# Streaming a layer's weights in 4 MB loads instead of 1 MB loads

## What was changed

Units are loaded by a list of loads, each with a first unit and a count: 0 to 3 alone, 4 to 151 in fours, 152 and 153 as a pair, 154 and 155 alone. The last unit is still brought in four parts. In HBM the four units of a load lie interleaved, so that a partition's 32 KB are contiguous, and they land in four neighbouring slots of the ring, which keeps its eight slots. A load is issued when all the units that held its slots are used and when the load that many units back has landed: the unit that is waited for is the last of the load less four, or less twice the count. Whoever uses a unit waits for the whole load that it is in; there is one semaphore for each first slot.

```diff
@@ -76,9 +76,21 @@
 UNITS += [("wide", n) for n in range(sum(kind == "wide" for kind, _ in UNITS), W_END * STEPS)]
 OUT_UNITS = STEPS
 RING = 8
-IN_FLIGHT = 3
+IN_FLIGHT = 4
+LOAD_PLAN = ((4, 1), (152, 4), (154, 2), (156, 1))
 W_SLOTS = 2
 UNIT_ELEMS = DEEP_KT * NB
+
+LOADS = []
+for _until, _count in LOAD_PLAN:
+    LOADS += [(u, _count) for u in range(sum(c for _, c in LOADS), _until, _count)]
+assert sum(c for _, c in LOADS) == len(UNITS)
+LANDED = {}
+_loads_of_slot = [0] * RING
+for _first, _count in LOADS:
+    _loads_of_slot[_first % RING] += 1
+    for _i in range(_count):
+        LANDED[_first + _i] = (_first % RING, 16 * _loads_of_slot[_first % RING])
 
 
 T_IDENT, T_DIST, T_SLOPE, T_ZETA = 0, P, 2 * P, 2 * P + LH
@@ -295,22 +307,30 @@
 
         block = ctx.enter_context(nc.Block())
 
+        def wait_landed(engine, u):
+
+            slot, count = LANDED[u]
+            engine.wait_ge(raw_loaded[slot], count)
+
         @block.sync
         def _(sp):
-            def load_unit(u):
-
-                if u >= RING:
-                    kind, n = UNITS[u - RING]
+            def load_units(u, count):
+
+                for v in range(max(u, RING), u + count):
+                    kind, n = UNITS[v - RING]
                     if kind == "wide":
                         sp.wait_ge(wide_done, n + 1)
                     else:
                         sp.wait_ge(deep_lo, 2 * (n + 1))
-                if u >= IN_FLIGHT:
-                    landed = u - IN_FLIGHT
-                    sp.wait_ge(raw_loaded[landed % RING], 16 * (landed // RING + 1))
-                src = stream[u] if u < len(UNITS) - OUT_UNITS else w_out[u - (len(UNITS) - OUT_UNITS)]
+                landed = u + count - 1 - max(IN_FLIGHT, 2 * count)
+                if landed >= 0:
+                    wait_landed(sp, landed)
+                flat, start = (stream, u) if u < len(UNITS) - OUT_UNITS else (w_out, u - (len(UNITS) - OUT_UNITS))
+                src = flat[start * P:(start + count) * P, :].rearrange("(p c) e -> p (c e)", c=count)
+                slots = slice(u % RING, u % RING + count)
                 if u < LAST:
-                    sp.dma_start(w_raw[:, u % RING, :], src).then_inc(raw_loaded[u % RING], 16)
+                    dst = w_raw[:, slots, :].rearrange("p c e -> p (c e)")
+                    sp.dma_start(dst, src).then_inc(raw_loaded[u % RING], 16)
                     return
 
                 for k in range(OUT_KT):
@@ -323,14 +343,14 @@
             sp.dma_start(tab[:, :], tables).then_inc(tab_loaded, 16)
             sp.dma_start(vec[:, :], vectors).then_inc(vec_loaded, 16)
             sp.dma_start(x_s[:, 1, halves[1]], x[P:SEQ, halves[1]]).then_inc(x_loaded[1], 16)
-            for u in range(DEEP_UNITS):
-                load_unit(u)
+            for first, count in LOADS[:DEEP_UNITS]:
+                load_units(first, count)
             sp.dma_start(x_s[:, 0, :], x[0:P, :]).then_inc(x_loaded[2], 16)
-            for u in range(DEEP_UNITS, len(UNITS)):
-                load_unit(u)
-                if u == Q_T_AT:
+            for first, count in LOADS[DEEP_UNITS:]:
+                load_units(first, count)
+                if first <= Q_T_AT < first + count:
                     sp.dma_start(decay_s[OWN, :], decay).then_inc(decay_loaded, 16)
-                if u == GR_T_AT[0]:
+                if first <= GR_T_AT[0] < first + count:
                     sp.dma_start(res[:, :], x_own).then_inc(res_loaded, 16)
 
             for part in range(OUT_PARTS):
...
-                pe.wait_ge(raw_loaded[u % RING], 16 * (u // RING + 1))
+                wait_landed(pe, u)
...
@@ -1000,13 +1020,26 @@
         w = w_in[:, col:col + NB].reshape(DEEP_UNITS, DEEP_KT, P, NB)
         deep.append(w.transpose(0, 2, 1, 3).reshape(DEEP_UNITS, P, UNIT_ELEMS))
     by_kind = {"wide": np.concatenate(wide), "deep": np.concatenate(deep)}
-    return np.stack([by_kind[kind][n] for kind, n in UNITS[:-OUT_UNITS]])
+    return by_load(np.stack([by_kind[kind][n] for kind, n in UNITS[:-OUT_UNITS]]), 0)
+
+
+def by_load(units, first_unit):
+
+    import numpy as np
+
+    rows = []
+    for first, count in LOADS:
+        if first_unit <= first < first_unit + len(units):
+            load = units[first - first_unit:first - first_unit + count]
+            rows.append(load.transpose(1, 0, 2).reshape(count * P, UNIT_ELEMS))
+    return np.concatenate(rows)
 
 
 def out_stream(w_out, half):
 
     w = w_out[:, half * HALF:(half + 1) * HALF].reshape(2, OUT_STEPS, 2, P, 2, OUT_PARTS, OUT_NB)
-    return w.transpose(5, 1, 3, 0, 2, 4, 6).reshape(OUT_UNITS, P, UNIT_ELEMS)
+    units = w.transpose(5, 1, 3, 0, 2, 4, 6).reshape(OUT_UNITS, P, UNIT_ELEMS)
+    return by_load(units, len(UNITS) - OUT_UNITS)
 
 
 def build_program(bacc):
```

More of the change, by code:

```diff
@@ L353, in split_hi @@
                 u = UNITS.index(("deep", n))
-                act.wait_ge(raw_loaded[u % RING], 16 * (u // RING + 1))
+                wait_landed(act, u)
                 for e in range(2):
@@ L1018, in build_program @@
     x, x_own = given("x", (SEQ, D)), given("x_own", (P, NB))
-    stream = given("stream", (len(UNITS) - OUT_UNITS, P, UNIT_ELEMS))
-    w_out = given("w_out", (OUT_UNITS, P, UNIT_ELEMS))
+    stream = given("stream", ((len(UNITS) - OUT_UNITS) * P, UNIT_ELEMS))
+    w_out = given("w_out", (OUT_UNITS * P, UNIT_ELEMS))
     vectors, tables, decay = given("vectors", (P, V_COLS)), given("tables", (P, T_COLS)), given("decay", (CHUNK, RET_COLS))
```

## The computation

```python
h = rmsnorm(x, norm_w)
aq, ak, av, az, rq, rk, rv, rz, ga, gr = split_cols(h @ w_in)
o_a = window_attention(aq, ak, av, q_norm_w, k_norm_w, sinks)   # 32 heads, 4 KV heads, chunks of 64
o_r = retention(rq, rk, rv, gn_w)                               # 8 heads, chunkwise, decayed
y_a = (o_a * silu(az)) @ w_br_attn
y_r = (o_r * silu(rz)) @ w_br_ret
out = x + (sigmoid(ga) * y_a + sigmoid(gr) * y_r) @ w_out
```

## The kernel as it stood

| | us |
|---|---|
| time, median of 3 runs | 513.11 (511.83 to 514.22) |
| the profiled execution | 512.31 |
| its span, slowest core | 510.5 (cores 503.4 to 510.5) |
| TensorE busy | 393.6 (77%) |
| VectorE busy | 96.3 (19%) |
| ScalarE busy | 72.2 (14%) |
| chain that ended last, DMA's share | 96% |
| SyncE's queue waiting for a stream load to land | 394.6 |

### Profiler output for the unedited kernel

The page is one execution under the profiler, slowest core; times in us unless marked ns, Lnnn a source line. Parts: engine busy times, 40 slices in busy tenths (PEclk is TensorE's granted clock), DMA queues, the critical chain, the costliest instruction groups (busy, mean ns, idle before and its releaser), DMA issues.

```text
span 510.5 us, 4617 instructions; the slowest of 8 cores (503.4 to 510.5 us)
## 1 busy us (share of the span) xinstructions
PE 393.6 (77%) x1944; PEld 181.6 (36%) x1944; DVE 96.3 (19%) x175; ACT 72.2 (14%) x116; POOL 1.4 (0%) x6
## 2 busy tenths in 40 slices
PE   2589759799967969594978999887986666666665
PEld 2353234454514333241625544332333333111143
DVE  1554411450112210101003501110100020301000
ACT  1541210362011110101003211010010000000000
POOL 0000000000000000000000000000000000000000
PEclk9989979999998989899798999999999999999999
DMA  8999999999999999999999999999999999999996
GB/s 190 333 333 335 332 332 331 321 319 335 335 337 322 316 333 342 336 340 337 338 319 334 340 334 336 341 335 329 325 338 334 340 331 343 335 331 336 337 340 214
DMA packets 24212, 166.80 MB, mean 327 GB/s; under 512 B 2880, under 2 KB 3264, under 8 KB 4224
## 3 DMA queue, kind: packets, MB, share of 16 engines
q1 hardware_dynamic: 24128, 166.52, 98.4%
q0 software_dynamic: 64, 0.00, 0.0%
HBM read 166.24 MB, written 0.26 MB: 326 GB/s over the span
## 4 chain that ended last, share of the span: by engine, by line
DMA 96%; PE 2%; SPq 1%; issue 1%; DVE 0%; ACT 0%; DVEq 0%
DMA w_raw<-stream 90%; DMA w_raw<-w_out 6%; PE wide_acc L842 1%; PE deep_acc L775 0%; PE deep_acc L777 0%; PE deep_acc L776 0%; PE wide_acc L823 0%; DVE w_lo L488 0%; ACT w_hi L359 0%; SPq L310 0%; SPq L313 0%; SPq L325 0%; DVE out_s L739 0%; SPq L324 0%; SPq L323 0%
## 5 line engine op out<-in xcount | busy, mean ns | idle before, releaser
L823 PE MATMUL wide_acc<-w_raw,hT_own 128*64 128x512 f32 x704 | 162.7, 600 | 19.7 <-DMA w_raw<-stream 19.6
L823 PEld LDWEIGHTS wide_acc<-w_raw,hT_own 128*64 128x64 f32 x704 | 45.9, 136 | 116.0 <-issue 79.0
L775 PE MATMUL deep_acc<-w_hi,hT_hi 128*128 128x512 f32 x80 | 38.7, 484 | 31.8 <-DVE w_lo L488 31.8
L488 DVE TENSOR_TENSOR w_lo<-w_raw,w_hi 128x1024 fp32r<-128x1024 f32 x24 | 28.5, 1223 | 133.6 <-ACT w_hi L359 133.4
L818 PE MATMUL wide_acc<-w_raw,uT 128*64 128x256 f32 x256 | 31.2, 385 | 18.6 <-DMA w_raw<-stream 18.6
L823 PE MATMUL wide_acc<-w_raw,grT 128*64 128x512 f32 x128 | 31.0, 604 | 17.9 <-DMA w_raw<-stream 17.9
L776 PE MATMUL deep_acc<-w_lo,hT_hi 128*128 128x512 f32 x80 | 37.3, 466 | 0.0
L777 PE MATMUL deep_acc<-w_hi,hT_lo 128*128 128x512 f32 x80 | 37.3, 466 | 0.0
L823 PE MATMUL wide_acc<-w_raw,gaT 128*64 128x512 f32 x128 | 31.0, 605 | 7.5 <-DMA w_raw<-stream 7.3
L359 ACT ACTIVATE w_hi<-w_raw 128x1024 fp32r<-128x1024 f32 x24 | 24.3, 1050 | 75.0 <-DMA w_raw<-stream 70.5
L775 PEld LDWEIGHTS deep_acc<-w_hi,hT_hi 128*128 128x128 f32 x80 | 18.7, 233 | 44.9 <-DVE w_lo L488 22.5
(11 more groups left out here) (123 smaller groups left out, 196.1 us busy)
## 6 DMA issues: line engine op xcount, KB each, us to landing
w_raw<-stream SPq DMA_DIRECT2D x148, 1024.0 KB, 9.4
w_raw<-w_out SPq DMA_DIRECT2D x7, 1024.0 KB, 9.3
x_s<-x SPq DMA_DIRECT2D x2, 512.0 KB, 6.6
x_s<-x SPq DMA_DIRECT2D x1, 1024.0 KB, 11.6
w_raw<-w_out SPq DMA_DIRECT2D x4, 256.0 KB, 7.3
res<-x_own SPq DMA_DIRECT2D x1, 256.0 KB, 9.5
out<-out_s SPq DMA_DIRECT2D x2, 128.0 KB, 4.5
tab<-tables SPq DMA_DIRECT2D x1, 146.0 KB, 4.3
```

The costliest lines, as they stand in the source:

```text
L488: nc.vector.tensor_tensor(w_lo[:, s % W_SLOTS].rearrange("p k n -> p (k n)"), w_raw[:, u % RING, e * WIDE_KT * NB:(e + 1) * WIDE_KT * NB], ...
L775: nc.tensor.matmul(dst, hT_hi[:, kt, toks], hi, start=(kt == 0), stop=False)
L823: ins = nc.tensor.matmul(acc[a * CHUNK:(a + 1) * CHUNK, :], own_cols(pair, kt), w[:, k, a, :], start=first, stop=last)
```

## Expected

The weight stream, at 333 GB/s without a pause, was taken to bound the kernel, and the change to remove TensorE's slack. Losses of 36, 5, 17 and 3 us sum to 61, less up to 15: 560 us predicted, range 530 to 585.

## Timing with the edit

The edit cost 9.6% of the run time.

The changed kernel took 562.75 us, median of 9 runs (557.99 to 563.46), against 512.67 us for the kernel before, measured again beside it. The ratio is 1.0961, with a 95% interval of 1.0933 to 1.0989. It is slower by 50.1 us, and it moves the same 166 MB. A tenth execution took 567.0 us with the cores of one die slower at a lower granted clock, and such executions are left out of every ratio with an interval, but not out of the medians of the experiments.

What follows compares the result with a forecast made beforehand.

Steps and rivals of the forecast that it cites:

- The main cause: Weight stream with two 4 MB slots: stays full only if TensorE finishes a group within about 9 us of its landing.
- Deep units and attention: Six groups with a deep unit first to third lose about 6 us each, 36 us; attention steps add some 5 us.
- uT steps: Stretch with uT products: TensorE busy 12 us per group, period 15 instead of 12.6 us over seven groups, 17 us lost.
- Wide units alone: Groups of four wide units: use takes 7.3 us, within the about 9 us at hand, so no loss.
- The end: End of the kernel: its first pair waits for the last 4 MB load, adding 3 us.
- A higher rate with longer rows: Weight stream: longer rows might raise its rate, up to 15 us set against the loss, which no row shows.

Runs made afterwards that it cites:

- the kernel before with less work: The kernel before the change, with two of every three deep and uT matmuls left out, all loads and waits kept: 504.02 us, ratio 0.9995.
- the changed kernel with less matmul work: The changed kernel with two of every three deep and uT matmuls left out, all loads and waits kept: 541.88 us, ratio 1.0736.

## Looking back

### Why the prediction was right, and which of its terms were mis-sized

The prediction said 560 us (530 to 585) and slower with a chance of 0.91; the kernel took 562.75 us. The mechanism held, and several sizes did not.

**The main cause, as forecast.** The change turns eight separate slots of 1 MB into two slots of four units (a group is the four units of one load). A slot's cycle is then strictly serial: 14.4 to 22.6 us from issue to landing (16.5 in the median, and longest where the other slot's load is still under way), then the use of all four units, mostly 7 to 17 us from the landing, then the next issue. Two such slots keep up with a stream of 12.6 us per group only if load and use together stay under 25.2 us. The runs show it. With pairs in the same eight units of SBUF, four slots of 2 MB, the kernel took 1.0066 times the time before; with groups of four that are issued together but land one by one it took 1.012 times; with the change it takes 1.096 times. Where filler matmuls made the use of groups longer still, it took 1.185 times. The load queue of the changed kernel waits 392.6 us for wide units to be used, where it had waited 394.6 us for landings.

**Deep units and attention, forecast 36 + 5 us.** The step was that each group with a deep unit in its first three places overruns the slack by 6 us, and that the attention steps add 5. Measured between the landings of units 15 and 83: 35.2 us on the slowest core, 26.0 us in the mean. The two parts were not separated. A group with a deep unit first was used in 16.2 us (reckoned 15.2). With two thirds of the deep and uT matmuls left out this stretch lost 12.1 us instead of 26.0, so their length is on the path.

**uT steps, forecast 17 us.** This term was mis-sized the most. Measured between units 83 and 115: 7.7 us on that core, 10.1 us in the mean. The reckoned step was a period of 15 us per group, got by adding the fixed time of a transfer to 12 us of use. The period is half of load plus use, (14.4 + 12.9) / 2 = 13.7 us: the two slots overlap, and the fixed time counts once for two groups. With the forecast's own terms that would be (12.6 + 3 + 12) / 2 = 13.8 us and some 8 us for seven groups.

**Wide units alone, forecast 0 us.** Measured 4.0 us between units 115 and 151 (3.8 in the mean). The step was that four wide units take 7.3 us, less than the 9 us at hand, so that nothing is lost. In that stretch a group was used up 9.3 us after its landing in the mean of the cores, and its load took 17.1 us: 26.4 us for two groups, over the 25.2. The clock is likely a part of the 2 us between 7.3 and 9.3. The first unit after a long wait took 3.68 us instead of 1.94, as TensorE then ran at 1.2 GHz instead of 2.4 (granted clock 0.50 from 342 to 344 us, after 5.35 us of idling). The Trainium skill says in "TensorE: Matmul & The Clock Gate", Part 1, that this is a gate which throttles by default and which activity releases; the trace agrees, with 3.68 us for those first eight matmuls and 3.65 us for the next sixteen of the kind, which follow work. No run kept the clock up in this stretch, so its share there is argued and not shown. Over the whole kernel the granted clock of the slowest core fell from 0.970 to 0.872, and TensorE's busy time rose by 22 us, which bounds what the clock can have cost. It is a consequence more than the cause. With filler matmuls that brought the first units of the uT groups back to full clock, that stretch regained 2.5 of 10 us, and with pairs of units TensorE was busy for 413.2 us, nearly the 415.7 us of the changed kernel, while the kernel took only 1.0066 times the time before.

**The end, forecast 3 us.** From the landing of unit 151 to the end of the span 20.5 us passed on the slowest core, where it had been 15.7: 4.8 us.

**A higher rate with longer rows, up to 15 us set against the loss.** The rate while the DMA engines worked is the mean rate over their busy share: 327 / 0.984 = 332 GB/s before, 297 / 0.869 = 342 GB/s after, 3% more. With rows of 16 KB and a full stream it was 331 / 0.980 = 338 GB/s, the same as 332 / 0.983 = 338 GB/s of the kernel before with less work on the same chip, so 16 KB rows bring nothing. With rows of 32 KB the changed kernel with less matmul work had 309 / 0.894 = 346 GB/s on that chip, 2% more. Whether these 2 to 3% come from the 32 KB rows or from the stretches in which other cores' streams stand still was not separated. "HBM Reference" of the Trainium skill, Specifications (TRN2), says that the two cores of a domain share its bandwidth and that a core alone measures well above its share. The slices of 375 to 399 GB/s agree with that, though no run here stopped one core's stream on purpose.

So 41 + 17 + 3 - 15 = 46 us was forecast. On the slowest core of the profiled executions it was 35.2 + 7.7 + 4.0 + 4.8 us, less 1.0 us before unit 15, which is 50.7 us. These stretches hold whatever the rate gave back, so the credit of 15 us has no measured term of its own. That the total came within 3 us is in part luck: the terms for the deep units and above all for the uT steps were too large, the wide units were missing, and the credit, which no row had shown, made up for it.

### What to carry to other kernels

In these runs the number of slots mattered more than the bytes in flight: with two slots and use that starts only when the whole slot has landed, the period is (load + use) / 2, load counted from issue to landing. Before merging loads, compare that with the stream's own time for a slot at the stage with the longest use, not with the average. Where 8 KB rows already fill the stream, as here, a larger transfer has little to win: rows of 16 KB gave nothing, rows of 32 KB at most 2 to 3% of rate. If units must be released in groups, let each part have its own landing: that cost 1.2% here and not 9.6%.

### What was not expected of the hardware

In the changed kernel one core of each pair 0 and 1, 2 and 3, 4 and 5, 6 and 7 loses much more than the other, though all eight run the same work. Between the landings of units 15 and 83 cores 0, 3, 5 and 6 took 245.5 to 250.3 us, cores 1, 2, 4 and 7 took 231.0 to 236.2 us. On another chip the same kernel gave 241.5 to 251.6 us for cores 0, 2, 5 and 7 and 228.3 to 233.5 us for the others: again one of each pair, not always the same one. Before the change all eight lay between 212.9 and 216.2 us. The spans follow (slower cores 553.9 to 561.3 us, the others 544.8 to 549.5 us). The metric is the slowest core, so this adds to the loss: 35 us in that stretch on the slowest core, 26 us in the mean. What fixes which core falls behind was not tried.

TensorE's granted clock had a third value beside 1 and 0.5. In the profiled executions on the other chips it was 0.812 for stretches of up to some 160 us, and matmuls far from any idle stretch then took 4.4 us by sixteen instead of 3.6. It came to cores 0 and 1, 2 and 3, 4 and 5 or 6 and 7 together, sometimes to several such pairs: in the kernel before with less work to cores 0 and 1 from 245 to 406 us and to cores 6 and 7 from 271 to 434 us, while cores 2 to 5 kept the full clock. It is no effect of the change, as both kernels had it. Where the stream sets the time it cost nothing: those four cores took 500.2 to 501.8 us, the other four 498.6 to 502.7 us. What sets it off was not tried.
